# Expert dots that read h from PSUM, and ScalarE function tables loaded by hand, in a two-layer decoder trunk

### What does this kernel compute?

```python
def peer_ffn(h, w_query, keys1, keys2, u, v):
    ...                                   # expert_id, gates: top 16 of 8 heads for each row
    act = jnp.einsum('cd,chkd->chk', xi, u[ids])      # a dot of the row with each picked u
    a = jax.nn.gelu(act, approximate=False) * g
    return jnp.einsum('chk,chkd->cd', a, v[ids])      # a weighted sum of the picked rows of v

def reference(x, ...):
    for l in range(DEPTH):
        x = x + hybrid_mixer(rms_norm(x, attn_norm_g[l]), ...)
        x = x + peer_ffn(rms_norm(x, ffn_norm_g[l]), ...)
    return rms_norm(x, final_norm_g)
```

### What does the change do?

`h_dot` is copied into `acc` by ScalarE at the end of each step, and the dots read it there. A new semaphore `s_hot` orders the copy after the previous sum has been added to x, and the dots after the copy. One table set, which has both log and exp, is loaded by hand at the start; the Gelu table is loaded ahead of Gelu and that set again behind it. There are 17 table loads in the program where there were 184.

```diff
+LOG_EXP = "natural_log_exp_and_others"
...
+        s_hot = sem("s_hot")
...
             def weigh(m):
                 act.wait_ge(s_dot, (m + 1) * PICKS + PICKS)
+                nc.scalar.preload_act_table(ACT.Gelu)
                 nc.scalar.activation(gel[:], dots[:], ACT.Gelu).then_inc(s_gel, 1)
-
+                nc.scalar.preload_act_table_set(LOG_EXP)
+
+            nc.scalar.preload_act_table_set(LOG_EXP)
             act.wait_ge(s_first, FIRST_LOADS)
...
                 norm_squares(n + 1, (n + 1) % TILES)
                 links[0] = 0
                 rsqrt(n + 1, 1, stat[:, 4:5], stat[:, 8:9])
+                act.wait_ge(s_acc_free, n + 1)
+                act.wait_ge(s_h, 4 * n + 4)
+                nc.scalar.copy(acc[:], h_dot[:]).then_inc(s_hot, 1)
...
             def dot_rows(m, i):
                 if i == 0:
-                    dve.wait_ge(s_h, 4 * m + 4)
+                    dve.wait_ge(s_hot, m + 1)
                 for j in range(G):
                     row = ring[:, u_slot(i, j), :]
                     dve.wait_ge(s_row[u_slot(i, j)], u_landed(m, i))
-                    nc.vector.tensor_tensor_reduce(row, row, h_dot[:], 1.0, 0.0, ALU.mult, ALU.add,
+                    nc.vector.tensor_tensor_reduce(row, row, acc[:], 1.0, 0.0, ALU.mult, ALU.add,
                                                    dots[:, i * G + j:i * G + j + 1]).then_inc(s_dot, 1)
```

### What does the profiler show before the change?

One profiled execution on the slowest core, in us unless ns is written; L12 is line 12 of the kernel. 1 busy time (PEld: TensorE's weight loads), 2 busy tenths in 40 slices (PEclk: granted clock), 3 DMA queues, 4 the chain that ended last, 5 costly groups with the idle time before them and its releaser, 6 DMA issues.

```text
span 3488.9 us, 30773 instructions
## 1 busy us (share of the span) xinstructions
PE 1939.2 (56%) x10529; PEld 1127.1 (32%) x10529; DVE 2005.6 (57%) x4889; ACT 561.4 (16%) x1065; POOL 2333.5 (67%) x2096
## 2 busy tenths in 40 slices
PE   7535357663866647653486436765376664750054
PEld 5433224332434323342153322443233432420011
DVE  1297823787157870668427792378716686088800
ACT  2410220013201141001310023001310113110000
POOL 1037866778667776668757786677766787678775
PEclk9667578865888558875697657875588855885588
DMA  5259999999999989999999999999999998999998
GB/s 211 81 201 414 323 379 412 412 377 324 389 412 413 350 303 411 411 413 351 370 413 411 413 328 385 412 412 368 325 392 412 414 355 315 412 410 336 387 408 341
DMA packets 318074, 1273.86 MB, mean 365 GB/s; under 512 B 35808, under 2 KB 37600, under 8 KB 301536
## 3 DMA queue, kind: packets, MB, share of 16 engines
q0 software_dynamic: 294912, 1073.87, 80.1%
q1 hardware_dynamic: 23008, 198.03, 13.9%
HBM read 1269.66 MB, written 2.10 MB: 365 GB/s over the span
## 4 chain that ended last, share of the span: by engine, by line
POOL 42%; DMA 23%; issue 13%; PE 12%; DVE 5%; ACT 4%; POOLq 0%; ACTq 0%; DVEq 0%
POOL ring L417 28%; POOL ring L436 13%; DMA ring<-in_v_dram,stage_v 11%; DMA ring<-in_u_dram,stage_u 10%; PE acc L676 4%; PE pa L482 3%; PE pa L471 3%; DMA w_ring<-in_w_blocks_dram 2%; DVE ring L1222 2%; PE pb L458 1%; ACT L800 1%; ACT L794 1%; PE yp L633 0%; PE yp L581 0%; ACT L793 0%
## 5 line engine op out<-in xcount | busy, mean ns | idle before, releaser
L417 POOL DMA_INDIRECT ring<-in_u_dram,stage_u x1024 | 1315.6, 1285 | 411.9 <-issue 297.0
L1222 DVE CUSTOM_DVE_ANT_0 ring<-ring,h_dot 128x1024 f32<-128x1024 f32 x1024 | 1219.0, 1224 | 258.1 <-DMA ring<-in_u_dram,stage_u 230.0
L436 POOL DMA_INDIRECT ring<-in_v_dram,stage_v x1024 | 994.5, 971 | 523.0 <-issue 287.8
L676 PE MATMUL acc<-ring,spread 128*32 128x512 f32 x4096 | 640.8, 762 | 390.0 <-DMA ring<-in_v_dram,stage_v 389.5
L471 PE MATMUL pa<-hT,w_ring 128*128 128x128 f32 x3584 | 440.8, 286 | 86.7 <-DVE scr L984 72.3
L471 PEld LDWEIGHTS pa<-hT,w_ring 128*128 128x128 f32 x3584 | 430.3, 202 | 123.9 <-issue 103.7
L676 PEld LDWEIGHTS acc<-ring,spread 128*32 128x32 f32 x4096 | 142.4, 127 | 797.3 <-issue 791.8
L482 PE MATMUL pa<-w_ring,hT 128*128 128x384 f32 (+1 forms) x768 | 283.2, 533 | 88.5 <-DMA w_ring<-in_w_blocks_dram 87.8
L458 PE MATMUL pb<-consts,scr 128*128 128x128 f32 (+1 forms) x408 | 116.8, 417 | 358.0 <-ACT scr L800 308.0
L1140 DVE MAX8 top<-scr 128x8 f32<-128x128 f32 x256 | 52.7, 279 | 414.7 <-ACTq L860 414.1
L482 PEld LDWEIGHTS pa<-w_ring,hT 128*128 128x128 f32 x768 | 165.7, 220 | 205.6 <-DMA w_ring<-in_w_blocks_dram 95.6
(11 more groups left out here) (155 smaller groups left out, 1974.1 us busy)
## 6 DMA issues: line engine op xcount, KB each, us to landing
w_ring<-in_w_blocks_dram SPq DMA_DIRECT2D x104, 1536.0 KB, 9.2
w_ring<-in_w_blocks_dram SPq DMA_DIRECT2D x24, 1024.0 KB, 8.0
ring<-in_u_dram,stage_u POOLq DMA_INDIRECT x1024, 7.3
ring<-in_v_dram,stage_v POOLq DMA_INDIRECT x1024, 11.2
x_all<-in_x_dram SPq DMA_DIRECT2D x4, 512.0 KB, 12.7
out_dram<-x_all SPq DMA_DIRECT2D x4, 512.0 KB, 6.0
w_kf<-in_w_in_kf_dram SPq DMA_DIRECT2D x8, 152.0 KB, 11.9
ffn_gain<-in_ffn_g_dram SPq DMA_DIRECT2D x2, 512.0 KB, 11.9
```

The lines of the kernel that those rows point to most:

```text
L417: pool.indirect_dma_start(out=ring[:, u_slot(i, j), :], out_offset=None, in_=u_d, in_offset=bass.IndirectOffsetOnAxis(ap=stage_u[:, i * G ...
L436: pool.indirect_dma_start(out=ring[:, v_slot(i, j), :], out_offset=None, in_=v_d, in_offset=bass.IndirectOffsetOnAxis(ap=stage_v[:, i * G ...
L676: mm = nc.tensor.matmul(acc[j * QUAD:(j + 1) * QUAD, c * 512:c * 512 + 512], spread[:, q % 2, j, first:first + QUAD], ring[:, v_slot(i, j) ...
L1222: nc.vector.tensor_tensor_reduce(row, row, h_dot[:], 1.0, 0.0, ALU.mult, ALU.add, dots[:, i * G + j:i * G + j + 1]).then_inc(s_dot, 1)
```

### What were the times without the change?

| what | value |
|---|---|
| time, median of 3 runs | 3501.17 us (3483.02 to 3514.87) |
| the profiled execution | 3491.0 us, span 3488.9 us |
| moved by DMA | 1273.86 MB, mean 365 GB/s; indirect gathers 1073.87 MB |
| busy: GpSimd / VectorE / TensorE / ScalarE | 2333.5 / 2005.6 / 1939.2 / 561.4 us |
| GpSimd, one gather of u / of v | 1285 / 971 ns (mean of 1024 each) |
| VectorE, one dot (L1222) | 1224 ns, x1024, and 82 ns to read its sum |
| VectorE, x + acc, 1024 wide (L1227) | 1217 ns, x8 |
| ScalarE, one table load | 1283 ns |

### What happened to the run time?

Change in run time: -5.0%.

The changed kernel takes 3323.14 us (median of 4 runs, 3321.33 to 3327.84), where the kernel before took 3501.15 us beside it: a ratio of 0.9497, 95% interval 0.9452 to 0.9541. It is 178 us faster. The profiled execution has a span of 3319.9 us against 3488.9, that is 169 us. The kernel before varies more than the changed one (3483 to 3515 us here); beside the later experiments its median over 7 runs was 3488.42 us, and their gains are counted from there. From that median the whole change is worth 165 us.

What follows compares the result with a forecast made beforehand. The prediction took the kernel to be bound by its gathers: by DMA in the first part, by held-up GpSimd later. Savings of 7 + 5 = 12 us a step, eight steps, about 96 us: 3501 - 96 = 3405 us, between 3320 and 3475.

Steps and rivals of the forecast that it cites:

- GpSimd is held up by dots with two inputs in SBUF, and freed by PSUM: Expert-input gathers: 1.89 us beside a dot, 0.94 beside an add reading PSUM; with h in PSUM about 1.25 instead of 1.6.
- one of the two rows that the prediction read it from: Trace row of a gather taking 0.94 us, said to lie beside an add whose input lies in PSUM.
- VectorE becomes the limit: Later 90 us of the expert-input gathers: dots get no shorter, VectorE already busy 83.04 us of 90.
- So the u stage can give up only 7 us a step, VectorE's idle time in 90 us: Later 90 us of the expert-input gathers: they can shrink by no more than VectorE's idle 7 us a step.
- The other bound of the prediction: The 90 us at 338 GB/s: at 412 GB/s they would take 16.2 us less a step.
- The hand-over gives 5 us a step: Last dot to first sum of output rows: 5 us counted of the 6.2 lost to the lower DMA rate.
- the 7.7 of six loads: ScalarE's chain from last dot to first sum of output rows: 7.7 us shorter without its six table loads.
- Elsewhere the table loads are hidden under DMA: Table loads outside the hand-over, 1.28 us each: hidden under DMA, so no gain was counted for them.
- The copy into PSUM is off the path: Each step's copy of h: about 1.1 us on ScalarE beside VectorE's turning of hT, adding nothing to the path.
- The other side, a dot made slower by PSUM: Dots at 1.4 us instead of 1.23: kernel about 3545 us; chance of slower by over 1% 0.07.
- The forecast sum: Whole kernel: 7 + 5 = 12 us a step over eight steps, about 96 us saved.

### Why was the prediction right in direction and too small in size?

In what follows, the u stage of a step is the time from its first gather of u to its last dot, and the hand-over is the time from there to the first sum of v rows on TensorE. There are eight of each.

**The main cause.** Most of the gain, 106 of the 169 us between the two profiled executions, comes from the dots reading h from PSUM: with that half of the change alone the kernel took 3386.3 us where the kernel before took 3488.4 beside it. The gathers of u fall from 1285 to 942 ns while the dots stay at 1.22 us. Before, GpSimd got one gather out for every two dots in a run of them; now one goes out every 1.25 us. GpSimd's waits for dots went from 108.6 to 282.7 us, VectorE's waits for rows of u from 230.0 to 152.1, and the rate of DMA in the later part of a u stage goes from 338 to 410 GB/s. The Trainium skill, "SBUF — State Buffer", section "Who interferes with whom", says that a VectorE instruction with two inputs in SBUF contends with a GpSimd instruction that reads SBUF, and that one with at most one such input, outside the perf modes that take both ports, does not. This case's runs agree: with the dots held 1.38 to 1.43 us apart by a wait, the gathers took 1129 ns with all operands in SBUF, 1167 ns with only the product stored in PSUM, and 945 ns with one input in PSUM.

**The second cause.** With the table loads alone the kernel took 3446.2 us, 42 us less than the 3488.4 before. The two halves together give some 21 to 24 us more than their sum (106.0 and 39.3 us alone, 169.0 together, by the profiled spans), as a short hand-over is of use only when the next gathers have been issued in time: with gathers of 1.29 us 11 of the first 16 were out at the first sum of v rows in the sixth step, with gathers of 0.94 us all 16.

Point by point:

- *GpSimd is held up by dots with two inputs in SBUF, and freed by PSUM.* Right, and shown by the runs above. But one of the two rows that the prediction read it from does not show it. The gather of 0.94 us said to lie beside an add with an input in PSUM (2104.19 us) starts while VectorE is idle, and the add starts 0.54 us later; a gather that is held is held near its start, so this one would have been quick in any case. The same trace has better ones: seven gathers that came to this point beside the 1.22 us add of `acc`, which lies in PSUM, to x took 0.94 to 1.01 us.
- *VectorE becomes the limit.* Right for most of the stages. In the sixth step VectorE is busy 98.11 of the last 101.37 us ahead of the last dot, and with half of each dot left out the kernel took 3280.0 us instead of 3323.1. DMA is close behind it: its rate there is 409 GB/s, against 412 in the stretches that were not held up before.
- *So the u stage can give up only 7 us a step, VectorE's idle time in 90 us.* This step failed, in size. The u stage gave up 107 us over eight steps, 13.3 a step. The idle time was read in too short a window: in the sixth step VectorE was idle 12.1 of the 111.76 us up to the last dot, and in the 101.37 us that do about the same work now it is idle 3.3. That is 8.8 of the 12.6 us of this stage; the other 3.8 us were not traced to a wait. The page of the kernel before had a wider bound: 230.0 us of VectorE's waits for rows of u over the whole kernel, of which 77.9 are gone. The first of the eight stages gave 17.5 us (why it gave more was not looked at) and the last 16.4, where the six between gave 7.9 to 14.0. The last has no attention for VectorE, and before the change GpSimd set its pace without a pause (busy 154.3 of 194.7 us, and 0.30 us idle ahead of each gather); it was counted as one more middle step. The other bound of the prediction, 16.2 us a step from the rate of DMA, holds for the mean of 13.3.
- *The hand-over gives 5 us a step.* The number is right, 38 us over eight steps or 4.8 each, but the working is only in part, so there is luck in it. The chain of ScalarE got shorter by 5.9 us in the sixth step (16.3 to 10.4), not by the 7.7 of six loads: two hand-written loads stand in it, Gelu's and the one back, and four fewer are 5.1 us. And the 5 us were to come from a DMA rate that recovers; instead the rate in the 40 us behind the last dot fell from 363 to 328 GB/s.
- *Elsewhere the table loads are hidden under DMA.* Failed for the first step and the end. In the first step no gathers run, its attention is a plain chain, and the first gather starts 22.9 us earlier; the end gave 3.2 us.
- *The copy into PSUM is off the path.* Nothing speaks against it. The eight copies take 1.02 us each, and a dot waited for one of them once, 0.8 us. From the first sum to the next gather it is 1198.2 us after 1196.0, and 1195.7 with the PSUM half alone.
- *The other side, a dot made slower by PSUM.* It did not come: 1224 and 1218 ns.

The forecast sum was 56 for the u stage and 40 for the hand-over; the traces have 107 and 38, and 26 for the start and the end that the sum left out. The measured time, 3323 us, lies at the lower edge of the range, 3320 us, for that reason.

The timeline shows the table loads directly. The kernel before, exp and then log of one head (start, duration, engine, line):

```profile
2097.85 0.42 ACT L793 ACTIVATE scr<-scr 128x256 f32<-128x256 f32 x1 [9.22 <-DVE scr L1057]
...
2098.28 1.28 ACT L794 ACT_TABLE_LOAD   x1
...
2099.57 0.42 ACT L794 ACTIVATE scr<-scr 128x256 f32<-128x256 f32 x1
```

and the changed kernel:

```profile
1964.29 0.42 ACT L795 ACTIVATE scr<-scr 128x256 f32<-128x256 f32 x1 [8.91 <-DVE scr L1065]
...
1964.73 0.42 ACT L796 ACTIVATE scr<-scr 128x256 f32<-128x256 f32 x1
```

From exp to log it is 1.72 us before and 0.44 after. The Trainium skill, "ScalarE: Activation LUTs", section "Table sets: the hidden batching unit", names one set that holds both exp and the logarithm; the trace agrees: the kernel before had 103 table loads ahead of the heads' exp and log (48, 40 and 15 at their three lines), and the changed one has none there.

### What carries over to other kernels?

Where GpSimd issues gathers beside VectorE work, look at the duration of one gather beside each VectorE operation. Gathers that start in step with the VectorE instructions, one for every one or two of them, are waiting for them; here an input moved to PSUM freed them. Such a gain lasts only until the next engine is the slower one, so read that engine's idle time from the start of the stage to the instruction that ends it, and price the first and the last step by themselves, as other work runs beside them. When a trace row is to show that one operation does not disturb another, see that they overlap at the moment that matters. Two savings on one path may need each other: a shorter hand-over paid in full only when the data behind it was already on its way.

### What did the runs show of the hardware?

- A dot of 1024 fp32 columns takes the same time with its second input in PSUM (1218 ns) as in SBUF (1224 ns).
- The contention is one-sided here. The gathers were stretched from 0.94 to 1.99 us, and the dots beside them kept their spacing of 1.145 us (1.14 in the changed kernel).
- With two inputs in SBUF a gather seems to be held near its start until the running dot ends, and ends 0.81 us after that: so it was for 450 of the 496 gathers of u that took 1 us or more in the kernel before. The period of the gathers was 2.29 us with dots 1.145 us apart, 1.37 with dots 1.38 apart, and 1.43 with dots 1.43 apart.
- Spacing the dots by a wait, with everything in SBUF, cost only 8 us in all (3446 to 3454 us, the latter one run), since the gathers went from 1289 to 1129 ns.
